# Two of the eight conditioning vectors of the delta layer: their scaled sums are made on GpSimd instead of VectorE

**Profiler page.** The page is one execution under the profiler, slowest core; times in us unless marked ns, Lnnn a source line. Parts: engine busy times, 40 slices in busy tenths (PEclk is TensorE's granted clock), DMA queues, the critical chain, the costliest instruction groups (busy, mean ns, idle before and its releaser), DMA issues.

```text
span 1782.8 us, 25300 instructions
## 1 busy us (share of the span) xinstructions
PE 1709.7 (96%) x10214; PEld 1067.6 (60%) x10214; DVE 774.3 (43%) x1573; ACT 302.9 (17%) x659; POOL 45.6 (3%) x86
## 2 busy tenths in 40 slices
PE   8999999999999999998999999999999999999998
PEld 3876644454444438887956454544444487778884
DVE  2658422222122215797775222222222357745864
ACT  1111401100000003340114010000000232321121
POOL 0100000000000000000000000000000000000000
PEclk9999999999999999999899999999999999999999
DMA  9977799999999996875276999999999976323421
GB/s 402 374 278 325 297 419 424 425 425 425 424 425 425 426 373 230 301 297 205 96 307 248 424 425 424 424 425 425 425 425 425 385 307 254 118 95 122 162 77 49
DMA packets 82093, 576.81 MB, mean 324 GB/s; under 512 B 9133, under 2 KB 11437, under 8 KB 12849
## 3 DMA queue, kind: packets, MB, share of 16 engines
q1 hardware_dynamic: 70992, 494.68, 67.4%
q0 software_dynamic: 10976, 80.43, 11.8%
HBM read 574.01 MB, written 1.06 MB: 323 GB/s over the span
## 4 chain that ended last, share of the span: by engine, by line
PE 62%; DMA 17%; SPq 12%; DVE 5%; issue 2%; ACT 1%; DVEq 0%; ACTq 0%
PE ps L341 60%; SPq L1571 10%; DMA wbuf<-in_moe_gu 10%; DMA wP<-in_moe_gu 3%; PE ps L345 2%; DMA wbuf<-in_ev_in 2%; DMA slab<-in_moe_gu 1%; DVE hma L568 1%; SPq L1593 1%; DMA wbuf<-in_ada 1%; ACT xT L348 0%; DVE gds L772 0%; ACT slab L348 0%; SPq L1585 0%; PE ps L466 0%
## 5 line engine op out<-in xcount | busy, mean ns | idle before, releaser
L341 PE MATMUL ps<-slab 128*128 128x128 f32 (+9 forms) x3336 | 563.6, 369 | 7.2 <-DMA slab<-in_moe_gu 3.8
L341 PEld LDWEIGHTS ps<-slab 128*128 128x128 f32 (+4 forms) x3336 | 354.3, 171 | 181.9 <-issue 163.8
L341 PE MATMUL ps<-hma,wbuf 128*128 128x256 f32 (+2 forms) x1648 | 365.5, 380 | 1.4 <-DMA wbuf<-in_ev_in 0.7
L341 PE MATMUL ps<-wbuf,slab 128*32 128x512 f32 (+2 forms) x1080 | 318.7, 620 | 23.2 <-DMA wbuf<-in_moe_gu 20.7
L341 PEld LDWEIGHTS ps<-hma,wbuf 128*128 128x128 f32 (+1 forms) x1648 | 305.9, 191 | 51.8 <-issue 8.9
L341 PEld LDWEIGHTS ps<-wbuf,slab 128*32 128x32 f32 (+2 forms) x1080 | 96.6, 135 | 168.2 <-issue 127.4
L348 ACT ACTIVATE slab<-ps 128x256 f32<-128x256 f32 (+3 forms) x113 | 50.3, 463 | 847.2 <-PE ps L341 828.2
L1839 DVE TENSOR_TENSOR slab<-ps,slab 128x256 f32<-128x256 f32 x44 | 18.7, 425 | 366.8 <-ACT slab L348 366.8
L568 DVE SCALAR_TENSOR_TENSOR hma<-wbuf,cs,hma 128x1024 f32<-128x1024 f32 x102 | 130.8, 1282 | 12.0 <-DMA wbuf<-in_ada 7.9
L341 PE MATMUL ps<-hma,cst 128*32 128x256 f32 (+3 forms) x424 | 121.9, 490 | 1.6 <-DVE hma L568 1.6
L341 PE MATMUL ps<-cst 128*32 128x512 f32 (+7 forms) x410 | 110.9, 503 | 1.7 <-DVE slab L3316 0.7
(11 more groups left out here) (295 smaller groups left out, 1463.6 us busy)
## 6 DMA issues: line engine op xcount, KB each, us to landing
wbuf<-in_moe_gu SPq DMA_DIRECT2D x91, 1024.0 KB, 24.4
slab<-in_moe_gu SPq DMA_DIRECT2D x64, 1024.0 KB, 22.4
wbuf<-in_ada POOLq DMA_DIRECT2D x60, 1024.0 KB, 5.5
wbuf<-in_moe_d SPq DMA_DIRECT2D x53, 1024.0 KB, 26.2
cst<-in_moe_gu SPq DMA_DIRECT2D x48, 1024.0 KB, 23.9
wbuf<-in_od_in SPq DMA_DIRECT2D x30, 1024.0 KB, 5.2
hma<-in_moe_gu SPq DMA_DIRECT2D x28, 1024.0 KB, 23.8
slab<-in_moe_d SPq DMA_DIRECT2D x23, 1024.0 KB, 15.5
```

Of the source, the lines that this page charges most:

```text
L341: return e.matmul(o, lhsT, rhs, start=start, stop=stop, skip_group_check=skip)
```

**Timings so far.**

| quantity | value |
|---|---|
| median of three runs | 1775.7 us |
| profiled execution: its time / its span | 1784.56 us / 1782.8 us |
| TensorE busy | 1709.7 us (96%) |
| VectorE busy | 774.3 us (43%) |
| ScalarE busy | 302.9 us (17%) |
| GpSimd busy | 45.6 us (3%) |
| chain that ended last | TensorE 62%, DMA 17%, SyncE's queue 12%, VectorE 5% |
| granted TensorE clock, mean | 0.984 |

**Computes.**

```
s   = silu(c)                                  # 1024 values
mod = s @ w_block + b_block                    # one conditioning vector, 1024 values
h   = norm(x) * (1 + scale) + shift            # scale, shift, gate are such vectors
```

**Modification.** Vectors 11 and 12 are made on GpSimd. [...] The transfers stay on GpSimd's queue, in the same order; each part is computed two transfers after its own was issued. VectorE's program loses 16 steps. The other six vectors of the layer, and the places where TensorE and ScalarE take up the totals, are unchanged.

```diff
--- before.py
+++ after.py
@@ -542,6 +542,7 @@
                                                       (14, 1, False), (15, 1, False), (16, 1, False), (17, 1, False)]
         WHOLE = (0, 1)
         E_ADA, D_ADA, A_ADA = range(2, 8), range(8, 16), range(16, 20)
+        D_POOL = (11, 12)
 
         def ada_at(n, q):
             if n < 2:
@@ -585,6 +586,24 @@
             if wait:
                 e.wait_ge(*on("ada_used", x // 4, x % 4))
             e.dma_start(ada_at(n, q), A["ada"][TASKS[n][0], q]).then_inc(*G.arrive(f"ada_w{(4 * n + q) % d}", ("ada", n, q)))
+
+        def ada_part_pool(e, n, q):
+
+            total = acc[:, n % 2, :]
+            e.wait_ge(*on("landed", ("ada", n, q)))
+            for i in range(2):
+                k = 2 * q + i
+                w = ada_at(n, q)[:, i * 1024:i * 1024 + 1024]
+                if k == 0:
+                    e.wait_ge(*on("ada_col", n - 2))
+                    t = ts(e, total, w, cs[:, TASKS[n][1], 0:1], None, ALU.mult)
+                else:
+                    e.wait_ge(*on("ada_sum", n, k - 1))
+                    ts(e, w, w, cs[:, TASKS[n][1], k:k + 1], None, ALU.mult).then_inc(*G.up("ada_part", n, k))
+                    e.wait_ge(*G.now)
+                    t = e.tensor_tensor(total, total, w, ALU.add)
+                t.then_inc(*G.up("ada_sum", n, k))
+                G.also("ada_used", n, q)
 
         def ada_sum_pe(e, n):
 
@@ -2070,7 +2089,12 @@
         def delta_pool(e):
             e.wait_ge(*on("n_n", "m0", 0, 0))
             e.memset(raw[:, :, :, 0:3], 0.0).then_inc(*G.up("raw"))
-            ada_pool(e, D_ADA)
+            for n in D_ADA:
+                for q in range(4):
+                    ada_load(e, n, q, 3, 4 * n + q - 3 >= 4 * D_ADA[0])
+                    n2, q2 = (n, q - 2) if q > 1 else (n - 1, q + 2)
+                    if n2 in D_POOL:
+                        ada_part_pool(e, n2, q2)
 
         def first_unit_pe(e, m, parts=(0, 1, 2, 3)):
 
@@ -2429,7 +2453,7 @@
             chain(e.tensor_tensor(d_g, d_g, d_tz, ALU.add))
             chain(e.tensor_tensor(d_g, d_g, bc(d_ea, 2), ALU.mult))
             ts(e, d_g, d_g, -1.0, None, ALU.mult).then_inc(*V.up("d_g"))
-            steps = ada_steps(e, D_ADA)
+            steps = ada_steps(e, [n for n in D_ADA if n not in D_POOL])
 
             def masked(i):
                 for j, g, h, m in blocks(i):
@@ -2472,14 +2496,12 @@
                 if n == 8:
                     for i2 in range(4):
                         normed("d_q", d_q, "d_qn", i2, 128 ** -0.5)
-                some(steps, (2, 2, 2, 3, 2, 4, 2, 2, 1, 4, 2, 2)[n])
+                some(steps, (2, 2, 2, 3, 2, 4, 2, 2, 1, 4, 0, 0)[n])
                 if n == 8:
                     ada_dve(e, 8)
             for i in range(4):
                 normed("d_k", d_k, "d_kn", i, 1.0)
-            some(steps, 1)
             ada_dve(e, 9)
-            some(steps, 2)
             for i in range(4):
                 e.wait_ge(*on("d_ktc", i))
                 if i == 0:
@@ -2501,8 +2522,6 @@
                 t.then_inc(*V.up("d_at", i))
                 e.tensor_tensor(flat(d_qk[:, 8 * i:8 * i + 8, :]), p2[:, :], flat(d_dt[:, 8 * i:8 * i + 8, :]),
                                 ALU.mult).then_inc(*V.up("d_qk", i))
-                if i == 0:
-                    some(steps, 2)
             for i in range(4):
                 e.wait_ge(*on("d_gr", i))
                 x = flat(d_q[:, 2 * i:2 * i + 2, :])
@@ -2542,8 +2561,7 @@
                         continue
                     e.tensor_tensor(tt, tt, eight(bank("d_u2", lv, i)[:, :]), ALU.subtract).then_inc(
                         *V.up("d_tt", lv, i))
-                some(steps, 1)
-            some(steps, 1)
+            some(steps, 2)
             ada_dve(e, 12)
             for c in range(4):
                 m, off = c // 2, (c % 2) * 64
```

**Estimate beforehand.** The prediction took TensorE to bound the kernel over most of its span. Steps leaving VectorE would save 2.9 + 2 x 0.7 = 4.3 us, carried to the end, giving 1771.5 us, in a range of 1766 to 1778 us.

**Outcome.** New time over old: 1.0069, so slower.

The changed kernel is slower: 1790.62 us, the median of six runs (1789.17 to 1796.0), against 1777.22 us for six runs of the kernel before (1772.4 to 1781.64). The ratio is 1.0069, with a 95% interval of 1.0051 to 1.0087, or about 12 us; the two medians lie 13.4 us apart. The forecast was 1771.5 us, 0.24% faster, in a range of 1766 to 1778 us.

What follows compares the result with a forecast made beforehand.

Steps and rivals of the forecast that it cites:

- The size of a step on GpSimd: For 1024 columns on GpSimd: 1.9 us addition plus 1 to 1.9 us scaling, 3 to 4 us, 24 to 31 us a vector.
- Vector 12 was forecast for 832 us: On GpSimd, vector 11 ready near 803 us and vector 12 near 832 us, 20 us before its old end.
- The threshold: In the delta layer, TensorE should not wait for GpSimd unless a GpSimd step takes over 5 us.
- The way to a slower time: GpSimd, contending for buffers, takes 6 us a step and slows VectorE; TensorE waits some 15 us; 1786 us; slower: chance 0.15.
- the sum: Time saved by taking VectorE's steps off the delta layer's chain of waits: 2.9 + 2 x 0.7 = 4.3 us.
- The gain: Sixteen steps leave VectorE in the delta layer; only four lie on the chain of waits, worth 4.3 us.
- two steps between the products: VectorE's steps at 805.24 and 806.89 us, before the second half of the masked products; counted whole, about 2.9 us.
- two in the inverse: VectorE's steps at 844.54 and 851.34 us, each delaying a level's first masking by about 1.2 us; counted 0.7 us each.
- a way to no change: TensorE's unexplained pauses in the inverse grow by what is saved before them, leaving about 1 us; within 0.2%: chance 0.35.

**Why the prediction was wrong.**

The main cause: GpSimd makes the two vectors in one chain of 88.5 us (from 775.99 to 864.46 us in the changed kernel's trace), and TensorE, which takes vector 12 in a fixed place, had taken it at 855.30 us before. From 776 us on that chain alone sets when TensorE goes on there, 9.3 us later than before. With GpSimd only filling buffers for about as long, and TensorE waiting for it, the kernel took 1.0070 of the time before, against 1.0069 for the change itself; with nobody waiting for the fills, 1.0005. With the change as it is and vector 12 taken later by TensorE the ratio fell to 1.0017.

- **The size of a step on GpSimd failed.** The prediction put a step at 3 to 4 us, 1.9 for the addition and 1 to 1.9 for the scaling, from an addition of 1536 columns (2.9 us) and a fill of 1032 (0.95 us), and had nothing for the issue of transfers between the steps. The addition took 2.42 us: against the 2.9 us for 1536 columns it did not shrink in proportion. The scaling took 2.88 us, longer than the addition. With a transfer to issue every second step, a step is 5.8 us. Vector 12 was forecast for 832 us and came at 864 us.
- **The threshold was right, and passed.** The prediction said that TensorE would not wait unless a step took over 5 us. It took 5.8. The way to a slower time that it named, 6 us a step with VectorE slowed too, a vector ready near 870 us and a kernel of 1786 us, is nearly what happened: 864 us and 1790.6 us. It had been given a chance of 0.15, too little for a term that rested on two operations of another size and kind.
- **GpSimd left VectorE alone in the sum, and does not.** The prediction had this only in its unlikely case. VectorE's 32 scalings of 128x128 took 21.6 us instead of 6.9, and TensorE waited 9.4 us for what stands behind them, and then ran at a granted clock of 0.50 up to 815 us. With the same operations on GpSimd and nobody waiting for their results, the kernel took 1.0028 of the time before; with nothing on GpSimd and the sums left out, 0.9945. So this costs 14.8 us by itself. In the changed kernel it is mostly hidden: by an estimate from the traces, TensorE without it would have been at the place of vector 12 at 846.4 us, and would have waited 18 us for GpSimd. Taking vector 12 later did not alone make the change pay, and fills, which hold VectorE up less, did not either. GpSimd's chain with no hold-up at all was not run.
- **The gain was real, and larger than forecast.** The prediction counted 2.9 us for two steps between the products and 1.4 us for two in the inverse, 4.3 us in all. With the sums left out on every engine the kernel was 9.8 us faster, 7 us among runs of like clock. The 2.9 us are borne out in the trace: moving these two alone took 2.9 us out of that place, and 2.2 us off the time, though with an interval that includes nothing. Two things were not in the sum. The granted clock was 0.66 from 810 to 815 us, behind TensorE's wait there, and 1.00 with the wait gone. And TensorE's pauses in the inverse, 0.45, 1.81 and 1.61 us before, came to 0.85 and 0.39 us. The 1.4 us for the two steps in the inverse agree with the 1.3 us that TensorE waited for them.
- **TensorE's pauses were named as a way to no change.** In all they shrank in the kernel without sums. They grew from 3.9 to 4.1 us with two steps moved, and stayed, at 1.8 us twice, with vector 12 alone on GpSimd and kept apart from VectorE's work; they may be why that one gained 4 us and not 9. What causes them stays open. No run here took them alone.

Two complete kernels beat both: all steps on VectorE with vector 12's moved out of the products and most of the inverse (1774.13 us, ratio 0.9971, interval 0.9962 to 0.998), and vector 12 alone on GpSimd, started when VectorE turns to operations that read PSUM, and taken late (1773.8 us, ratio 0.9977, interval 0.9963 to 0.9991).

**What to carry to other kernels.**

Before work moves to a slower engine, add up its whole chain there, with every issue and wait between, and lay it against the place where the result is taken: two vectors of 44 us each, one behind the other, did not fit 79 us. Move the place where it is taken along with the work. And look at what the other engine does in that window, by operand: beside GpSimd, VectorE's operations on SBUF alone cost up to six times as much, while those that read PSUM cost the same. When two costs run in parallel, an experiment that removes one shows only by how much it is the later one; removing both, then adding each, shows what they are. Here one of the two was added alone, the hold-up (14.8 us); the other, the late vector, is an estimate.

**What the runs showed of the hardware.**

- A scaling of 128x1024 float32 by a column took GpSimd 2.88 us, an addition of two such tiles 2.42 us, a fill of that size 0.96 us. The Trainium skill's "GPSIMD Engine Reference", section 4.1 "Engine selection", has one-input operations on GpSimd at roughly line rate, and two-input ones about twice as slow as VectorE. The addition agrees (VectorE took 1.28 us for a multiply-and-add of that size). The scaling does not: VectorE took 0.75 us.
- VectorE's 32 scalings of 128x128, 6.9 us alone, took 14.3 us beside GpSimd's scalings, 16 us beside its fills, 21.6 us beside scalings and additions in turn and 42.5 us beside additions. Its operations on two SBUF tiles of 128x512, 0.69 us alone, took up to 2.8 us beside additions, up to 1.65 us beside scalings and 0.69 us beside fills. Its operations of that size with a PSUM tile among their inputs took 0.69 us beside all of them.
